# One pass for the ids and gates of all experts, a reordered first expert, and a GpSimd join in a two-layer mixture-of-experts kernel

### Which function is being tuned?

```python
for i in range(2):
    m = short_conv_mixer(x, ...) if i == 0 else chunked_sgu_mixer(x, ...)
    x = layer_norm(ALPHA * x + m, ln_mix_g[i], ln_mix_b[i])
    f = grouped_moe(x, router_w, router_bias, moe_w_gate[i], moe_w_up[i], moe_w_down[i])
    x = layer_norm(ALPHA * x + f, ln_ffn_g[i], ln_ffn_b[i])

def grouped_moe(...):       # each token goes to 2 of 16 experts, both in one group of 4
    scores = sigmoid(xt @ router_w)
    ...
    for e in range(16):
        h = silu(xt @ w_gate[e]) * (xt @ w_up[e])
        y = y + gates[:, e:e+1] * (h @ w_down[e])
```

### What does the change do?

The ids of experts 3 to 15 and the gates are now made in one pass of seven columns per slot instead of two passes of three and four; the pass is spread over expert 1's gate and up products, one token tile after every second unit. VectorE computes the gates (`route_gates`) first, then expert 1's first four `lo` units, three of the four one-hot matrices, expert 0's hidden values, and the fourth matrix after them. Expert 0's last two units are done gate half first and up half second, and its SiLU waits for the gate half alone. The one-hot matrices are 112 columns wide instead of 128.

In layer 0's join, tile 1 is loaded by SyncE, as tile 0 is, and added by two GpSimd instructions; tiles 2 and 3 stay with accumulating DMAs. Eighteen small matmuls with no use of their result go before and after the transposes of tile 0. The loads of the last norm's parameters are issued near the end of the experts. Two semaphores are merged with others, and the overflow branch follows the narrower matrices.

```diff
@@ -291,8 +291,8 @@
         slot_gate = place("slot_gate", [P, E], F32, bsb_at + 512)
         odx = place("odx", [P, E], I32, bsb_at + 576)
 
-        Y = [[[place(f"Y{l}_{k}", [P, D], F32, o * KB)] for k, o in enumerate(offs)]
-             for l, offs in ((0, (0, 4)), (1, (48, 52)))]
+        Y = [[[place(f"Y{l}_{k}_{t}", [P, D], F32, o * KB) for t, o in enumerate(offs)] for k, offs in enumerate(both)]
+             for l, both in ((0, ((0, 48), (4, 52))), (1, ((48,), (52,))))]
...
         def slots_hot(eng, out_, pos, t, es=slice(0, E)):
 
             n = es.stop - es.start
-            return eng.tensor_tensor(out_[:, es, :], iota_s[:, None, :].to_broadcast([P, n, P]),
-                                     pos[:, t, es, None].to_broadcast([P, n, P]), ALU.is_equal)
+            return eng.tensor_tensor(out_[:, es, 0:T], iota_s[:, None, 0:T].to_broadcast([P, n, T]),
+                                     pos[:, t, es, None].to_broadcast([P, n, T]), ALU.is_equal)
 
         def rows_by_slot(chain, layer, es=slice(0, E)):
 
             by = scr[layer]["by_slot"]
...
@@ -849,11 +851,14 @@
 
                 def load(k, t):
                     sp.dma_start(Y[layer][k][t][:, :], y_rows[layer][k * S + t * P:k * S + (t + 1) * P, :]) \
-                      .then_inc((first_in, second_in)[k][t], 16)
+                      .then_inc(tile1_in[k] if t else (first_in, second_in)[k][0], 16)
 
                 wait_rows_out(sp, layer)
-                for k in range(2):
-                    load(k, 0)
+                for t in range(2 - layer):
+                    if t == 1:
+                        wait_lo(sp, dn0(layer, E - 1) + DN - 1)
+                    for k in range(2):
+                        load(k, t)
 
             experts(0)
...
@@ -944,13 +949,19 @@
                 for e in range(STORED + 1):
                     turn(e)
                 wait_rows_out(pool, layer)
-                for t in range(1, NT):
+                for t in range(2 - layer, NT):
                     pool.dma_start(X[:, t, :], y_rows[layer][t * P:(t + 1) * P, :], accum_op=ALU.add) \
                         .then_inc(first_in[t], 16)
-                for t in range(1, NT):
-                    pool.wait_ge(first_in[t], 16 * (layer + 1))
+                for t in range(2 - layer, NT):
+                    pool.wait_ge(first_in[t], 16 if t == 1 else 16 * (layer + 1))
                     pool.dma_start(X[:, t, :], y_rows[layer][S + t * P:S + (t + 1) * P, :], accum_op=ALU.add) \
                         .then_inc(second_in[t], 16)
+                    if layer == 0 and t == 2:
+                        wait_lo(pool, V0 + 1)
+                        pool.wait_ge(tile1_in[0], 16)
+                        chain.step(nc.gpsimd.tensor_tensor(X[:, 1, :], X[:, 1, :], Y[0][0][1][:, :], ALU.add))
+                        pool.wait_ge(tile1_in[1], 16)
+                        nc.gpsimd.tensor_tensor(X[:, 1, :], X[:, 1, :], Y[0][1][1][:, :], ALU.add).then_inc(tile1_added, 1)
 
             experts(0)
             overflow_pool(pool, 0, spare)
...
@@ -1073,7 +1084,10 @@
                     copy(xgT_hi[:, :, 0:T], slots(ps[:, 5:7, :])).then_inc(xgT_hi_ready, 1)
 
                 def silu(c, step=0, i=0):
-                    act.wait_ge(unit_used, at(INDEX, gu0(layer, c) + GU - 1, step, i) + 1)
+                    if is_zero(c):
+                        act.wait_ge(half_done, 2 * layer + 1)
+                    else:
+                        act.wait_ge(unit_used, at(INDEX, gu0(layer, c) + GU - 1, step, i) + 1)
                     if c + m0:
                         act.wait_ge(hid_ready, plus(c + m0, i))
                     nc.scalar.activation(sgate[0:T, :], ps[0:T, 0, :], ACT.Silu).then_inc(silu_ready, 1)
...
                 act.wait_ge(xgT_ready, m0 + 1)
                 copy(x0[:, 0:4, 0:T], slots(ps[:, 5:6, :])).then_inc(xgT_hi_ready, 1)
                 preload(ACT.Silu)
-                params(layer, 1, ffn_par[layer])
                 for t in range(NT):
                     act.wait_ge(xrow_out[t], 16 * (layer + 1))
                     nc.scalar.activation(X[:, t, :], X[:, t, :], ACT.Copy, scale=ALPHA)
-                for k in range(4, GU):
-                    split_hi(act, gu0(layer, 1) + k)
                 x_hi(1)
                 silu(0)
+                split_hi(act, gu0(layer, 1) + 4)
                 h_hi(0)
+                for k in range(5, GU):
+                    split_hi(act, gu0(layer, 1) + k)
                 turn(0)
                 turn(1)
                 with act.Fori(0, 6) as i:
                     turn(2, i)
                     turn(3, i)
+                params(layer, 1, ffn_par[layer])
...
             def combine(layer):
 
                 preload(ACT.Sqrt)
-                if layer == 0:
-                    split_hi(act, V0 + 2)
                 root(8 * layer + 4, 0)
                 def scale(t):
                     act.wait_ge(rooted, t + 1)
                     nc.scalar.activation(X[:, t, :], X[:, t, :], ACT.Copy, scale=rstd[:, t:t + 1]).then_inc(scaled, 1)
 
                 if layer == 0:
+                    split_hi(act, V0 + 2)
                     split_hi(act, V0 + 3)
                     finish(0, 0)
                     for k in range(4, 8):
...
@@ -1424,12 +1438,12 @@
                          .then_inc(hot0_ready, 1)
                 slots_hot(dve, hot[layer][t], posm, t, slice(0, NA)).then_inc(hot_ready, 1)
 
-            def route_ids(layer, first):
-
-                es, bank = (slice(0, NA), IDA[layer]) if first else (slice(NA, E), IDR[layer])
-                dve.wait_ge(ids_ready, 2 * layer + (1 if first else 2))
-                chain.step(nc.vector.tensor_copy(scr[layer]["by_slot"][:, es, 0:3],
-                                                 ps[:, bank, 3 * es.start:3 * es.stop].rearrange("p (e a) -> p e a", a=3)))
+            def route_ids(layer):
+
+                es, bank = slice(0, NA), IDA[layer]
+                dve.wait_ge(ids_ready, layer + 1)
+                chain.step(nc.vector.tensor_copy(scr[layer]["by_slot"][0:T, es, 0:3],
+                                                 ps[0:T, bank, 3 * es.start:3 * es.stop].rearrange("p (e a) -> p e a", a=3)))
                 rows_by_slot(chain, layer, es).then_inc(idx_ready, 1)
 
             def route_most(layer):
@@ -1460,8 +1474,10 @@
 
             def slot_gates(layer):
                 dve.wait_ge(gates_by_slot, layer + 1)
-                chain.step(nc.vector.tensor_copy(scr[layer]["by_slot"][:, :, 3:7],
-                                                 ps[:, 7, 0:4 * E].rearrange("p (e a) -> p e a", a=4)))
+                chain.step(nc.vector.tensor_copy(scr[layer]["by_slot"][0:T, :, :],
+                                                 ps[0:T, 7, 0:7 * E].rearrange("p (e a) -> p e a", a=7)))
+                rows_by_slot(chain, layer, slice(NA, E)).then_inc(idx_ready, 1)
+                dve.wait_ge(idx_ready, 2 * layer + 2)
                 out_rows(chain, layer)
                 gates_of_slots(chain, layer).then_inc(slot_gate_ready, 1)
...
@@ -1493,6 +1509,8 @@
 
                 def hidden(c, i=0):
                     dve.wait_ge(silu_ready, plus(c + m0 + 1, i))
+                    if is_zero(c):
+                        dve.wait_ge(unit_used, gu0(layer, 0) + GU)
                     if c + m0:
                         dve.wait_ge(hT_ready, plus(c + m0, i))
                     nc.vector.tensor_tensor(hid[0:T, :], sgate[0:T, :], ps[0:T, 1, :], ALU.mult).then_inc(hid_ready, 1)
@@ -1543,18 +1561,18 @@
 
                 dve.wait_ge(xgT_ready, m0 + 1)
                 nc.vector.tensor_copy(x0[:, 4:8, 0:T], slots(ps[:, 6:7, :])).then_inc(xgT_lo_ready, 1)
+                route_gates(layer)
                 for k in range(4):
                     own_lo(gu0(layer, 1) + k)
-                for t in range(NT):
+                for t in range(NT - 1):
                     slots_hot(dve, hot[layer][t], posm, t, slice(NA, E)).then_inc(hot_ready, 1)
-                route_ids(layer, False)
-                route_most(layer)
                 x_lo(1)
                 hidden(0)
+                slots_hot(dve, hot[layer][NT - 1], posm, NT - 1, slice(NA, E)).then_inc(hot_ready, 1)
+                h_lo(0)
                 for k in range(4, GU):
                     own_lo(gu0(layer, 1) + k)
-                h_lo(0)
-                route_gates(layer)
+                route_most(layer)
                 turn(0, gates=True)
                 turn(1)
                 with dve.Fori(0, 6) as i:
...
@@ -1592,7 +1610,10 @@
                     mean_var(8 * layer + 4, 0)
 
                 def add_sum(t):
-                    dve.wait_ge(second_in[t], 16)
+                    if t == 1:
+                        dve.wait_ge(tile1_added, 1)
+                    else:
+                        dve.wait_ge(second_in[t], 16)
                     dve.wait_ge(sum_ready, t + 2)
```

(119 more changed lines are left out.)

### What does the profiler show before the change?

How to read it: one execution, slowest core, us unless ns; L and a number is a source line. 1 busy time by engine, 2 the same in 40 slices (tenths; PEclk the granted TensorE clock), 3 DMA queues, 4 the chain that set the end, 5 groups by cost and what they waited for, 6 DMA issues and landing times.

```text
span 1139.1 us, 15522 instructions
## 1 busy us (share of the span) xinstructions
PE 1108.8 (97%) x5516; PEld 876.7 (77%) x5516; DVE 835.1 (73%) x1023; ACT 665.0 (58%) x761; POOL 89.6 (8%) x104
## 2 busy tenths in 40 slices
PE   9999999899999999998999999999989999999996
PEld 8888888577777777766888888888757777777774
DVE  4554556699999999987616454535679999998996
ACT  4422323578888888862517333223558888888873
POOL 2000000111111111010000000000101111111113
PEclk9999999999999999999999999999999999999998
DMA  8925421599999999987213322340389999999986
GB/s 331 392 90 207 148 93 72 202 374 408 378 381 391 376 390 377 392 269 252 108 66 148 111 75 74 132 164 37 120 298 395 387 376 394 380 379 385 379 291 168
DMA packets 51753, 295.97 MB, mean 260 GB/s; under 512 B 8932, under 2 KB 9092, under 8 KB 22128
## 3 DMA queue, kind: packets, MB, share of 16 engines
q1 hardware_dynamic: 35232, 249.58, 56.8%
q0 software_dynamic: 9328, 21.96, 6.8%
q10 hardware_dynamic: 7136, 23.71, 5.5%
HBM read 277.07 MB, written 29.62 MB: 269 GB/s over the span
## 4 chain that ended last, share of the span: by engine, by line
PE 91%; DVE 4%; DMA 3%; ACT 1%; issue 0%; DVEq 0%; ACTq 0%; SPq 0%; POOLq 0%
PE ps L481 27%; PE ps L483 27%; PE ps L482 27%; DMA X<-y_rows 2%; PE ps L1923 2%; DVE hot L518 1%; PE ps L2138 1%; PE ps L1829 1%; PE ps L2006 1%; PE ps L1946 1%; DVE lo L477 1%; PE ps L1847 1%; PE ps L2040 1%; PE ps L1818 1%; DMA y_rows<-y,odx 1%; DMA raw<-in_w_dense 0%
## 5 line engine op out<-in xcount | busy, mean ns | idle before, releaser
L477 DVE TENSOR_TENSOR lo<-raw,hi 128x1024 fp32r<-128x1024 f32 x320 | 378.7, 1221 | 87.0 <-ACT hi L466 85.6
L466 ACT ACTIVATE hi<-raw 128x1024 fp32r<-128x1024 f32 x320 | 332.2, 1058 | 129.8 <-PE ps L483 98.4
L481 PE MATMUL ps<-hi,xgT_hi 128*112 128x512 f32 x480 | 189.9, 396 | 0.0
L483 PE MATMUL ps<-hi,xgT_lo 128*112 128x512 f32 x480 | 188.6, 393 | 0.0
L482 PE MATMUL ps<-lo,xgT_hi 128*112 128x512 f32 x480 | 187.4, 390 | 0.0
L477 DVE TENSOR_TENSOR lo<-raw_more,hi 128x1024 fp32r<-128x1024 f32 x128 | 155.1, 1222 | 15.0 <-ACT hi L466 6.0
L466 ACT ACTIVATE hi<-raw_more 128x1024 fp32r<-128x1024 f32 x128 | 134.8, 1058 | 32.8 <-PE ps L483 25.6
L481 PE MATMUL ps<-xT_hi,hi 128*128 128x512 f32 x320 | 126.5, 395 | 0.6 <-DVE lo L477 0.6
L482 PE MATMUL ps<-xT_lo,hi 128*128 128x512 f32 x320 | 124.7, 390 | 0.0
L483 PE MATMUL ps<-xT_hi,lo 128*128 128x512 f32 x320 | 124.6, 389 | 0.0
L483 PEld LDWEIGHTS ps<-hi,xgT_lo 128*112 128x112 f32 x480 | 83.8, 175 | 26.1
(11 more groups left out here) (211 smaller groups left out, 1458.6 us busy)
## 6 DMA issues: line engine op xcount, KB each, us to landing
raw<-in_w_moe SPq DMA_DIRECT2D x128, 1024.0 KB, 11.3
raw_more<-in_w_moe SPq DMA_DIRECT2D x64, 1024.0 KB
raw<-in_w_dense SPq DMA_DIRECT2D x39, 1024.0 KB, 4.9
y_rows<-X ACTq DMA_DIRECT2D x4, 2048.0 KB, 26.1
X<-y_rows POOLq DMA_DIRECT2D x12, 512.0 KB, 10.9
x_rows<-X ACTq DMA_DIRECT2D x8, 512.0 KB, 2.6
xT_raw<-in_x_t SPq DMA_DIRECT2D x4, 512.0 KB, 6.5
X<-in_x SPq DMA_DIRECT2D x1, 2048.0 KB, 9.5
```

Source lines behind the costliest of these rows:

```text
L466: nc.scalar.activation(hi[:, s, :], flat(raw_units(n)), ACT.Copy).then_inc(hi_ready, 1)
L477: eng.tensor_tensor(lo[:, s, :], flat(raw_units(n)), hi[:, s, :], ALU.subtract).then_inc(lo_ready, 1)
L481: nc.tensor.matmul(out_, a_hi, b_hi, start=first, stop=False)
L483: return nc.tensor.matmul(out_, a_lo, b_hi, start=False, stop=last)
```

### What were the times without the change?

| what | value |
|---|---|
| time, median of 3 | 1140.68 us (1140.24 to 1140.72) |
| profiled execution | 1140.74 us, span 1139.1 us |
| PE (TensorE matmul) busy | 1108.8 us, 97% of the span |
| DVE (VectorE) busy | 835.1 us, 73% |
| ACT (ScalarE) busy | 665.0 us, 58% |
| POOL (GpSimd) busy | 89.6 us, 8% |
| chain that ended last | PE 91%, DVE 4%, DMA 3%, ACT 1% |

### Faster or slower?

Run time stayed within half a per cent, down by 0.43%.

The changed kernel takes 1135.69 us, median of 5 runs (1134.80 to 1137.16), against 1140.68 us (1140.24 to 1141.51). The ratio is 0.9957 with a 95% interval of 0.9938 to 0.9976: about 5.0 us faster, where 15.4 us were forecast. The profiled execution took 1137.16 us, the longest of the five, with a span of 1135.5 us.

What follows compares the result with a forecast made beforehand. The prediction took TensorE, busy 97% of the span, to bound the kernel. It summed 10.4 us from the two expert starts and 5 us from the join to 15.4 us, giving 1125.3 us, range 1119 to 1133.

Steps and rivals of the forecast that it cites:

- the start of the experts: Both layers, expert 0's first product to its hidden transposes: 21.0 us falls to about 15.8 us, saving some 5.2 us each.
- the join: Layer 0: GpSimd adds end near 509 us, removing TensorE's 4.17 us wait and most slow clock, about 5 us saved.
- nothing would be paid later: Merged pass in the experts: costs as many matmuls as the gates' pass alone did, so no later cost.
- The rival that the weight stream takes the starts back: Experts: weight stream, 99% of DMA share, takes back both starts; with its other half, 1143 us; chance of slower 0.02.
- The other half of that rival: Layer 0's join: SyncE's wait before tile 1's loads holds the next weights 3.4 us longer; chance of slower 0.02.

### Why was the prediction wrong?

The direction held, and so did the mechanism of the two gains, at the start of the experts and at the join. The size did not: 15.4 us were forecast, 5.0 us measured. The main cause is a move in the diff to which the sum gave no term: the loads of the last norm's parameters, 1 MB in each layer, now start just ahead of the scatter of an expert's rows late in the stage, and that scatter took 2.2 us longer to land in layer 0 (9.3 against 7.1 us) and 2.7 us longer in layer 1 (8.0 against 5.3 us). With those loads alone put back, the kernel took 1129.93 us and its ratio to the kernel before went from 0.9957 to 0.9896, 7.0 us at 1141 us. The step that failed beside it is that nothing would be paid later: by the traces the narrower matrices cost 1.5 us in each layer.

- **The start of the experts: right.** The forecast was that with the ids moved behind, the stretch from expert 0's first product to its hidden transposes falls from 21.0 us to 15.8 us. It took 15.75 and 15.7 us in the two layers. VectorE's work just fitted, as forecast: in layer 0 its row split was done at 223.6 us, and it then waited 1.46 us for TensorE.
- **"Nothing is paid later": wrong, by 1.9 us in each layer.** The step counted 64 products in the merged pass, as in the gates' pass before, and took the price of one as unchanged. But the matrices had become 112 columns wide, and each product then cost 49 ns instead of 25 ns. With 128 columns again, and the pass otherwise as changed, a product took 25 ns and the pass 1.5 us less; the other 0.4 us came with the new order. The Trainium skill ("TensorE: Matmul & The Clock Gate", section "Weight-path perf modes — Fast Weight Load (FWL) and DoubleRow") says that the fast load is used when the number of weights is 128 and the type is not FP32; the trace agrees, with a weight load of 132 ns at 112 columns and 96 ns at 128, both bfloat16.
- **The join: the mechanism was right, its 5 us were cut to 2.7 us by the parameter loads.** Tile 1's loads were in at 505.0 us, not by 502, but GpSimd's adds ended at 507.4 us, near the 509 us forecast. TensorE's wait of 4.17 us for tile 1 went away with the slow clock behind it: from 513 to 530 us it was granted 1.00, where the kernel before had 0.76 from 519 to 524 us. But the scatter ahead of the join took 9.9 us to the next DMA, not 7.7 us as before, and the loads of rows behind it came late. That held tile 0 in two ways, side by side. The next layer's weights, which now stand behind four such loads in SyncE's queue, were issued at 493.10 us and the first pair landed at 509.2 us; ScalarE, whose program rounds that pair ahead of tile 0's transposes, waited 3.61 us for it. And GpSimd's second add met VectorE's step for tile 0, which took 3.23 us instead of 1.28 us (last section), and TensorE waited 1.74 us for VectorE before the transposes. So tile 0 lost the 3.1 us it had brought along. With the parameter loads back, the weights were issued only 0.34 us earlier, at 492.76 us, but landed at 506.4 us. With the parameter loads put back alone the join took 30.3 us against 35.3 us before, 5.0 us less, as forecast. With the new join taken out instead, the kernel took 1140.87 us, a ratio of 0.9997.
- **The end of the kernel: no term in the sum, 6.0 us in the profiled execution.** There the scatter of expert 13's rows, the last one, took 8.6 us to the next DMA instead of 5.9 us: in its first 3 us the DMA engines were busy all the time (a share of 1.00), against 0.51 before. Two accumulating DMAs follow it one after the other, and TensorE waited 2.92 us for the second. After that it ran at half the full clock, the 1.2 GHz level. These are windows of the changed kernel and, below, of the one with the loads put back (columns: window, length, busy us of PE, PEld, DVE, ACT and POOL with counts, granted clock, DMA share, GB/s):

```profile
1105.00:1113.00 8.00, 4.96 (x21) 3.26 (x19) 5.03 (x8) 3.16 (x5) 2.58 (x3) 0.95 1.07 212
1113.00:1119.00 6.00, 5.95 (x11) 3.49 (x11) 1.40 (x3) 1.15 (x1) 1.24 (x1) 0.50 0.64 126
```

```profile
1105.00:1113.00 8.00, 7.83 (x29) 4.94 (x28) 6.58 (x12) 3.82 (x6) 1.21 (x2) 1.00 0.79 157
1113.00:1119.00 6.00, 5.51 (x19) 3.19 (x17) 5.24 (x9) 2.69 (x4) 4.66 (x3) 1.00 0.00 0
```

  In the first kernel TensorE was busy 4.96 of 8 us and was then granted 0.50 for 6 us, in which it finished 11 matmuls. In the other it was busy 7.83 of 8 us, the clock stayed at 1.00, and it finished 19. So a scatter that landed 2.7 us late, and a last accumulating DMA 0.8 us longer than before, cost 6.0 us: a wait of 2.92 us and, as an estimate, 3 us for the 6 us at half the clock. The prediction has no term for the end of the kernel.
- **The rival that the weight stream takes the starts back: it did not.** From the last experts' one-hot transposes to the last expert's hidden transposes TensorE took 251.0 or 251.1 us in both kernels, in both layers. The other half of that rival, the next layer's weights held back by SyncE's wait ahead of tile 1's loads, did come: against the last expert's hidden transposes they were issued 4.4 us later than before, where 3.4 us were feared. With the parameter loads back they were still 4.2 us later, and the join gained its 5.0 us all the same.

The account closes on the spans: the starts gained 5.3 and 5.6 us and the join 2.7 us; the two passes lost 3.7 us and the end 6.0 us. That leaves 3.9 us, and the spans differ by 3.6 us (1139.1 and 1135.5 us). With the loads early and the matrices 128 columns wide, the kernel took 1127.59 us beside 1141.18 us for the one before: 13.6 us less by the medians and 12.1 us by the ratio of 0.9894 (0.9866 to 0.9921), still short of the 15.4 us forecast.

How the 1 MB delays the scatter inside the DMA engines was not tried. Nor was the join tried without the small matmuls, so their worth is open.

### What carries over to other kernels?

When a diff moves a bulk load, look at what its bytes stand beside at the new place, above all a small scatter on which a chain of further DMAs hangs: here a delay of 2.7 us became 6.0 us through a wait and the slow clock after it. Count a matmul's price by its form and not only by its number: cutting a stationary operand from 128 to 112 columns, to save VectorE 0.2 us a matrix, doubled the price of each small product and bought nothing, as VectorE still waited 0.88 us for TensorE at 128 columns. And an engine that gains time brings it only as far as the next wait, so each stage behind a gain needs its own look at what will end last there.

### What did the hardware show?

At the join, a VectorE step that reads two operands from SBUF stood still while GpSimd added. The kernel before, then the changed kernel, VectorE and GpSimd:

```profile
508.12 1.28 DVE L1352 SCALAR_TENSOR_TENSOR X<-X,mv,ffn_par 128x1024 f32<-128x1024 f32 x1
```

```profile
505.24 3.23 DVE L1366 SCALAR_TENSOR_TENSOR X<-X,mv,ffn_par 128x1024 f32<-128x1024 f32 x1
```

```profile
501.78 2.62 POOL L962 TENSOR_TENSOR X<-X,Y 128x1024 f32<-128x1024 f32 x1
505.00 2.39 POOL L964 TENSOR_TENSOR X<-X,Y 128x1024 f32<-128x1024 f32 x1 [0.59 <-DMA Y<-y_rows]
```

The VectorE step took 1.28 us before, and 1.28 us again in the changed kernel with GpSimd's adds taken out. In the changed kernel it started 0.24 us after GpSimd's second add and ended 1.1 us after that add's end (508.47 and 507.39 us), as if it had begun only then. With the parameter loads put back the add ended at 505.82 us, and the step, begun at 504.83 us, ended at 506.90 us, again 1.1 us behind. With the matrices 128 columns wide, VectorE's step began 0.09 us ahead of the add and took its 1.28 us, and the add took 3.40 us instead of 2.39 us. VectorE's adds during GpSimd's first add, which take one operand from PSUM, kept their 0.7 us. The Trainium skill ("SBUF — State Buffer", section "SBUF: two separate sides") calls the port pair that VectorE and GpSimd share an exclusive lock and names VectorE operations with two SBUF inputs, beside a GpSimd operation that reads SBUF, as one case; these rows agree. What the lock itself cost was not measured apart, as tile 0 also waited for its weights.
